# V2 projection with 128-row groups and staged copies, and the residual tile tracked in four chunks

**Profile.** One profiled execution on the slowest core, in us unless ns is written; L12 is line 12 of the kernel. 1 busy time (PEld: TensorE's weight loads), 2 busy tenths in 40 slices (PEclk: granted clock), 3 DMA queues, 4 the chain that ended last, 5 costly groups with the idle time before them and its releaser, 6 DMA issues.

```text
span 9047.4 us, 135672 instructions; the slowest of 8 cores (9009.7 to 9047.4 us)
## 1 busy us (share of the span) xinstructions
PE 6502.6 (72%) x35376; PEld 3239.7 (36%) x35808; DVE 4140.3 (46%) x7068; ACT 3029.6 (33%) x5877; POOL 563.7 (6%) x484
## 2 busy tenths in 40 slices
PE   0166787868687786877878686777868678786866
PEld 0023343434334343333434343343434334343433
DVE  0004546354454535545463544646354463635445
ACT  0005234242424423342342434334242433424242
POOL 0100101001010100101010010101001010100101
PEclk7577988889788887978888897888879788888978
DMA  9930313223132321413132131323223131322312
GB/s 128 132 134 34 131 71 112 98 75 140 43 122 74 108 103 70 145 38 126 71 113 102 71 144 45 120 75 112 94 79 140 47 121 72 112 94 80 135 52 98
DMA packets 126463, 873.85 MB, mean 97 GB/s; under 512 B 13216, under 2 KB 13344, under 8 KB 38112
## 3 DMA queue, kind: packets, MB, share of 16 engines
q1 hardware_dynamic: 106544, 753.20, 23.2%
q0 software_dynamic: 19152, 111.94, 6.4%
HBM read 876.33 MB, written 76.58 MB: 105 GB/s over the span
## 4 chain that ended last, share of the span: by engine, by line
PE 63%; DVE 17%; issue 7%; ACT 6%; another core or an unknown queue 3%; DMA 2%; POOL 1%; DVEq 0%; ACTq 0%; SPq 0%; POOLq 0%
PE bank L837 8%; PE bank L442 7%; PE bank L786 7%; PE bank L790 6%; PE bank L480 5%; PE bank L523 5%; PE bank L526 3%; PE bank L496 3%; PE bank L703 3%; DVE sb_arena L632 3%; PE bank L723 3%; PE bank L470 2%; PE bank L695 2%; PE bank L699 2%
## 5 line engine op out<-in xcount | busy, mean ns | idle before, releaser
L807 DVE SCALAR_TENSOR_TENSOR sb_arena<-bank,sb_pvec,sb_arena 128x510 f32<-128x510 f32 (+1 forms) x1536 | 1114.7, 747 | 84.2 <-DVE sb_arena L807 3.2
L503 DVE SCALAR_TENSOR_TENSOR sb_arena<-bank,sb_tabs 128x256 f32<-128x256 f32 (+1 forms) x1152 | 514.1, 453 | 1032.1 <-PE bank L496 852.6
L818 POOL TENSOR_TENSOR sb_arena<-sb_arena 128x512 bf16<-128x512 f32 x384 | 488.0, 1271 | 6935.8 <-PE bank L790 5075.3
L523 PE MATMUL bank<-sb_arena,sb_V 128*64 128x128 bf16 (+1 forms) x4096 | 729.1, 264 | 261.9 <-ACT sb_arena L505 241.7
L837 PE MATMUL bank<-sb_wbuf,sb_arena 128*128 128x512 bf16 x3008 | 702.5, 395 | 202.5 <-POOL sb_arena L818 199.1
L798 ACT ACTIVATE sb_arena<-bank,sb_pvec 128x512 f32<-128x512 f32 x768 | 560.5, 774 | 615.6 <-POOL sb_arena L818 241.3
L505 ACT ACTIVATE sb_arena<-sb_arena 128x256 bf16<-128x256 f32 (+1 forms) x1152 | 495.9, 439 | 761.0 <-DVE sb_arena L503 738.4
L526 PE MATMUL bank<-sb_arena,sb_ones_bf 128*64 128x128 bf16 (+1 forms) x4096 | 750.0, 270 | 0.0
L786 PE MATMUL bank<-sb_uT,sb_wbuf 128*128 128x512 bf16 x3008 | 727.0, 381 | 4.6 <-ACT sb_uT L757 0.9
L790 PE MATMUL bank<-sb_uT,sb_wbuf 128*128 128x512 bf16 x3008 | 725.4, 381 | 3.4
L442 PE MATMUL bank<-sb_uT,sb_wbuf 128*128 128x512 bf16 x3008 | 678.3, 382 | 11.9 <-ACT sb_uT L425 4.9
(11 more groups left out here) (110 smaller groups left out, 8666.5 us busy)
## 6 DMA issues: line engine op xcount, KB each, us to landing
sb_wbuf<-wsc SPq DMA_DIRECT2D x656, 1024.0 KB, 4.9
wsc<-wall POOLq DMA_DIRECT2D x41, 1024.0 KB, 75.6
sb_x1tok<-x POOLq DMA_DIRECT2D x16, 2048.0 KB, 14.7
sb_xst<-x SPq DMA_DIRECT2D x64, 512.0 KB, 6.2
y<-sb_x1tok POOLq DMA_DIRECT2D x16, 2048.0 KB, 8.1
sb_arena<-wada SPq DMA_DIRECT2D x12, 2048.0 KB, 8.9
sb_g12b<-gsc SPq DMA_DIRECT2D x4, 1024.0 KB
sb_lnbc<-lnp SPq DMA_DIRECT2D x1, 2048.0 KB, 29.4
```

Source lines behind the costliest of these rows:

```text
L503: ADD("dve", (lambda e, o_ap=o_ap, i_ap=i_ap, tb_ap=tb_ap: e.scalar_tensor_tensor(out=o_ap, in0=i_ap, scalar=0.125, in1=tb_ap, op0=ALU.mul ...
L523: ADD("pe", (lambda e: e.matmul(X_[rows, ocols], lhsT=vt[:, h * 64:(h + 1) * 64], rhs=pT_ap, start=st, stop=True, skip_group_check=True)), ...
L807: ADD("dve", (lambda e, PB=PB, dst=dst, ch=ch, k=k, sh=sh: e.scalar_tensor_tensor(out=dst[:, sh:T], in0=PB[:, 0:T - sh], scalar=pvec[:, PV ...
L818: ADD("pool", (lambda e: e.tensor_tensor(out=f_gT[:, pr, :], in0=gl, in1=cv, op=ALU.mult)), [gln, cvn], ["gT"])
```

**Starting point.**

| | before |
|---|---|
| time, median of 2 runs (lowest to highest) | 9041.35 us (9034.26 to 9048.43) |
| profiled execution: its time, its span | 9048.43 us, 9047.4 us |
| PE busy, matmuls | 6502.6 us (72%), 35376 |
| DVE busy | 4140.3 us (46%) |
| ACT busy | 3029.6 us (33%) |
| POOL busy | 563.7 us (6%) |
| chain that ended last, by engine | PE 63%, DVE 17%, issue 7%, ACT 6% |
| granted TensorE clock, slowest core | 0.838 |

**Reference program.**

```python
u = x * (1.0 + sc1) + sh1
proj = u @ w_in[l]
q, k, v, x_lru, lru_gate, gate_a, gate_r = jnp.split(proj, split_idx, axis=-1)
# groups (window, dilation): (128, 1), (512, 4), (2048, 16); v of the third one is V2
o_g, lse_g = dilated_window_attention(q[:, :, g], k[:, :, g], v[:, :, g], ...)
xr = causal_dwconv(x_lru, lru_conv_w[l], lru_conv_b[l])
h = rg_lru(xr, ...)
y_lru = (h * jax.nn.gelu(lru_gate)) @ w_proj_lru[l]
merged = jax.nn.sigmoid(gate_a) * y_attn + jax.nn.sigmoid(gate_r) * y_lru
x = layer_norm(ALPHA * x + g1 * (merged @ w_out[l]), ln1_g[l], ln1_b[l])
u2 = x * (1.0 + sc2) + sh2
# ... gated ConvFFN of u2, residual, second layer norm
```

**Patch.** The V2 projection takes 128 rows per group (every fourth token), ScalarE evicts each of the 4 groups into a staging tile in the arena, and 16 DMAs on SyncE's queue copy 32 partitions each from there to V2. x1tok has four names, x1t0 to x1t3, and is loaded and stored in four DMAs on GpSimd's queue. The output projection runs chunk by chunk, with both weight blocks at hand, and each chunk's layer norm is listed right behind it; the transposes that follow are done for chunks 0 and 1, then for chunks 2 and 3. The recurrence's copy to bf16 moves from ScalarE to GpSimd. The second layer norm has the same operations with the chunk's name in place of x1tok.

```diff
+        a_v2st = av(11264, 2048).rearrange("p (c n) -> p c n", c=4)
...
-                ADD("pool", (lambda e, tok0=tok0: e.dma_start(
-                    out=x1tok[:], in_=x_d[tok0:tok0 + T, :].rearrange("(j p) d -> p j d", p=P))),
-                    [], ["x1tok"], dma=True)
+                for j in range(4):
+                    ADD("pool", (lambda e, tok0=tok0, j=j: e.dma_start(
+                        out=x1tok[:, j, :], in_=x_d[tok0 + j * P:tok0 + (j + 1) * P, :])),
+                        [], ["x1t%d" % j], dma=True)
...
-                        for r in range(16):
+                        for c4 in range(4):
                             pb_, pbn = nbank()
                             for kc in range(KC):
-                                ADD("pe", (lambda e, kc=kc, r=r, pb_=pb_, wb_=wb_, w=w: e.matmul(
-                                    pb_[w * 32:(w + 1) * 32, :], lhsT=uT[:, kc, r:T:16], rhs=wb_[:, kc, :],
-                                    start=(kc == 0), stop=(kc == KC - 1), tile_position=(0, w * 32))), [wbn, "uT%d" % kc], [pbn])
-                            ADD("act", (lambda e, r=r, pb_=pb_, w=w: e.activation(
-                                out=V2[w * 32:(w + 1) * 32, r, :], in_=pb_[w * 32:(w + 1) * 32, :], func=AF.Copy)),
-                                [pbn, "V2_all"], ["V2"])
+                                ADD("pe", (lambda e, kc=kc, c4=c4, pb_=pb_, wb_=wb_: e.matmul(
+                                    pb_[:, :], lhsT=uT[:, kc, c4:T:4], rhs=wb_[:, kc, :],
+                                    start=(kc == 0), stop=(kc == KC - 1))), [wbn, "uT%d" % kc], [pbn])
+                            ADD("act", (lambda e, c4=c4, pb_=pb_: e.activation(out=a_v2st[:, c4, :], in_=pb_[:, :], func=AF.Copy)),
+                                [pbn], ["v2st%d" % c4])
+                            for sub in range(4):
+                                ADD("sp", (lambda e, c4=c4, sub=sub, w=w: e.dma_start(
+                                    out=V2[w * 32:(w + 1) * 32, c4 + 4 * sub, :], in_=a_v2st[sub:P:4, c4, :])),
+                                    ["v2st%d" % c4, "V2_all"], ["V2"], dma=True)
...
-                        ADD("act", (lambda e, xr=xr, xrb=xrb: e.activation(out=xrb, in_=xr, func=AF.Copy)), [xrn], [xrbn])
+                        ADD("pool", (lambda e, xr=xr, xrb=xrb: e.tensor_copy(out=xrb, in_=xr)), [xrn], [xrbn])
...
-                for nb in range(2):
-                    wb_, wbn = wblk(gctr); gctr += 1
-                    for j in range(4):
+                wbs = [wblk(gctr)]
+                wbs.append((wbuf[:, (gctr + 1) % NWB], "wb%d" % ((gctr + 1) % NWB)))
+                gctr += 2
+                for j in range(4):
+                    for nb in range(2):
+                        wb_, wbn = wbs[nb]
                         pb_, pbn = nbank()
...
-                            out=xs, in0=xs, scalar=ALPHA, in1=zt, op0=ALU.mult, op1=ALU.add)), [ztn, "x1tok"], ["x1tok"])
+                            out=xs, in0=xs, scalar=ALPHA, in1=zt, op0=ALU.mult, op1=ALU.add)), [ztn, "x1t%d" % j], ["x1t%d" % j])
...
-                for j in range(4):
                     layernorm(j, 0)
-                for kc in range(KC):
-                    pb_, pbn = nbank()
-                    for j in range(4):
...
-                    ADD("act", (lambda e, kc=kc, pb_=pb_, sq=sq: e.activation(
-                        out=uT[:, kc, :], in_=pb_[:, :], func=AF.Identity,
...
+                for pair in range(2):
+                    for kc in range(KC):
+                        pb_, pbn = nbank()
+                        for t_ in range(2):
+                            j = pair * 2 + t_
...
+                        ADD("act", (lambda e, kc=kc, pb_=pb_, sq=sq, pair=pair: e.activation(
+                            out=uT[:, kc, pair * 256:(pair + 1) * 256], in_=pb_[:, 0:256], func=AF.Identity,
...
                 for j in range(4):
                     layernorm(j, 2)
-                ADD("pool", (lambda e, tok0=tok0: e.dma_start(
-                    out=y_d[tok0:tok0 + T, :].rearrange("(j p) d -> p j d", p=P), in_=x1tok[:])),
-                    ["x1tok"], ["ystore"], dma=True)
+                    ADD("pool", (lambda e, tok0=tok0, j=j: e.dma_start(
+                        out=y_d[tok0 + j * P:tok0 + (j + 1) * P, :], in_=x1tok[:, j, :])),
+                        ["x1t%d" % j], ["ystore"], dma=True)
```

More of the change, by code:

```diff
@@ L298, in build_program @@
         s_stage = av(0, 8192, F32).rearrange("p (k n) -> p k n", k=KC)
-        M_BUFS = ["q%d_%d" % (g, hp) for g in range(3) for hp in range(HP)] + ["pT0", "pT1", "pT2", "pT3", "lt0", "lt1", "rec"]
+        M_BUFS = ["q%d_%d" % (g, hp) for g in range(3) for hp in range(HP)] + ["pT0", "pT1", "pT2", "pT3", "lt0", "lt1", "rec", "v2st0", "v2st1", "v2st2", "v2st3"]
         L_BUFS = ["%s%d" % (n_, i_) for n_ in ("xr", "th_r", "th_i", "a_", "s_", "hh", "gel", "xrb") for i_ in range(2)] + ["hgT"]
@@ L716, in build_program, with layernorm @@
                         ["sA", "sR"], ["mT"])
-                for nb in range(2):
-                    wb_, wbn = wblk(gctr); gctr += 1
-                    for j in range(4):
+                def layernorm(j, gi):
+                    for hf in range(2):
+                        ADD("dve", (lambda e, hf=hf: e.bn_stats(out=stats[:, hf, :], in_=x1tok[:, j, hf * 512:(hf + 1) * 512])),
+                            ["x1t%d" % j], ["stats"])
+                    ADD("dve", lambda e: e.bn_aggr(out=mv[:, 0:2], in_=stats[:].rearrange("p a b -> p (a b)")), ["stats"], ["mv"])
+                    ADD("act", lambda e: e.activation(out=mv[:, 2:3], in_=mv[:, 1:2], func=AF.Sqrt, bias=LN_EPS), ["mv"], ["mv"])
+                    ADD("dve", lambda e: e.reciprocal(out=mv[:, 3:4], in_=mv[:, 2:3]), ["mv"], ["mv"])
+                    ADD("dve", lambda e: e.scalar_tensor_tensor(out=x1tok[:, j, :], in0=x1tok[:, j, :], scalar=mv[:, 0:1],
+                                                                in1=lnbc[:, gi, :], op0=ALU.subtract, op1=ALU.mult),
+                        ["x1t%d" % j, "mv", "lnbc"], ["x1t%d" % j])
+                    ADD("dve", lambda e: e.scalar_tensor_tensor(out=x1tok[:, j, :], in0=x1tok[:, j, :], scalar=mv[:, 3:4],
+                                                                in1=lnbc[:, gi + 1, :], op0=ALU.mult, op1=ALU.add),
+                        ["x1t%d" % j, "mv", "lnbc"], ["x1t%d" % j])
+                wbs = [wblk(gctr)]
[4 more added lines that the diff above has]
+                        wb_, wbn = wbs[nb]
                         pb_, pbn = nbank()
@@ L725, in build_program @@
                                 start=(kc == 0), stop=(kc == KC - 1))), [wbn, "mT"], [pbn])
-                        zt = ztmp[:, (nb * 4 + j) % 2, :]
-                        ztn = "zt%d" % ((nb * 4 + j) % 2)
+                        zt = ztmp[:, nb, :]
+                        ztn = "zt%d" % nb
                         ADD("dve", (lambda e, pb_=pb_, zt=zt, nb=nb: e.tensor_tensor(
@@ L749, in build_program @@
-                for j in range(4):
-                    layernorm(j, 0)
-                for kc in range(KC):
-                    pb_, pbn = nbank()
-                    for j in range(4):
-                        ADD("pe", (lambda e, kc=kc, j=j, pb_=pb_: e.transpose(
-                            out=pb_[:, j * 128:(j + 1) * 128], in_=x1tok[:, j, kc * 128:(kc + 1) * 128], identity=ident[:])),
-                            ["x1tok", "ident"], [pbn])
-                    ADD("act", (lambda e, kc=kc, pb_=pb_, sq=sq: e.activation(
-                        out=uT[:, kc, :], in_=pb_[:, :], func=AF.Identity,
-                        scale=modfm[:, 24 + kc, sq:sq + 1], bias=modfm[:, 16 + kc, sq:sq + 1])),
-                        [pbn, "modfm"], ["uT%d" % kc])
+                            out=xs, in0=xs, scalar=ALPHA, in1=zt, op0=ALU.mult, op1=ALU.add)), [ztn, "x1t%d" % j], ["x1t%d" % j])
@@ new lines, in build_program @@
+                    layernorm(j, 0)
+                for pair in range(2):
[3 more added lines that the diff above has]
+                            j = pair * 2 + t_
+                            ADD("pe", (lambda e, kc=kc, j=j, t_=t_, pb_=pb_: e.transpose(
+                                out=pb_[:, t_ * 128:(t_ + 1) * 128], in_=x1tok[:, j, kc * 128:(kc + 1) * 128], identity=ident[:])),
+                                ["x1t%d" % j, "ident"], [pbn])
+                        ADD("act", (lambda e, kc=kc, pb_=pb_, sq=sq, pair=pair: e.activation(
+                            out=uT[:, kc, pair * 256:(pair + 1) * 256], in_=pb_[:, 0:256], func=AF.Identity,
+                            scale=modfm[:, 24 + kc, sq:sq + 1], bias=modfm[:, 16 + kc, sq:sq + 1])),
+                            [pbn, "modfm"], ["uT%d" % kc])
```

**Outcome.** Faster: a run takes 1.4% less time than it did.

The changed kernel is faster by 1.4%: the ratio of its time to that of the kernel before is 0.9861 (95% interval 0.9839 to 0.9884), about 126 us of 9041. The profiled execution took 8902.34 us, its span is 8901.3 us.

What follows compares the result with a forecast made beforehand. The prediction took TensorE to set the end in the three changed places of each of 16 windows. Its terms were 9041 - 178 (V2) - 48 (output projection, layer norm) + 20 (GpSimd copy) = 8835 us, stated as 8840, range 8740 to 9000.

Steps and rivals of the forecast that it cites:

- The mechanism: V2 projection: 16 DMAs write the one name V2, so each waits until the one before has landed.
- what the V2 projection keeps of its saving: V2 projection, per window: of 20.8 us less matmul time, 11.1 us remain; 178 us over 16 windows.
- the stand: TensorE before its first read of V2: it stands about 9.7 us a window, until the last copy lands.
- the rest of attention: Attention from the first read of V2 on: the forecast sum has no term for it.
- a step from copy to copy: Copies into V2: 1.6 us each, estimated from a small store whose dependent DMA starts 1.44 us later.
- the first landing: First copy into V2: lands some 5.6 us after the projection begins, after one group, its eviction and a shared queue.
- Output projection and layer norm: Output projection and first layer norm: 3 us a window less, 48 us in all, half of the transposes leaving the tail.
- VectorE's work, not its start: Layer norm after the output projection: VectorE starts some 12 us sooner per chunk, but its end moves only about 1 us.
- The copy on GpSimd: Recurrence's copy to bf16, moved to GpSimd: may cost 20 us in all.

**Why the prediction was right in kind and wrong in size.**

Forecast were 201 us less, about 8840 us; measured were 126 us less (ratio 0.9861).

**The mechanism was right: the copies chain, and the chain eats the saving.** The main cause of the small gain is the one name V2. Larger row groups take 21.2 us of matmuls a window off the chain, 339 us in all; TensorE then stands 236.3 us waiting for the last copy. With a name for each of the 16 copies and nothing else changed, the wait is gone and the kernel took 8670 us, 0.960 of the time before.

**The step that failed is what the V2 projection keeps of its saving: 11.1 us a window were forecast, 178 us in all, and 3.0 us were left, some 47 us.** Two things were wrong in it: the stand, given as 9.7 us and measured as 15.0, and the rest of attention, put at nothing and measured as 3.2 us more.

**The stand.** The prediction took 1.6 us for a step from copy to copy, from a small store whose dependent DMA started 1.44 us later; the step is 1.82 us, and over 15 steps that is 3.3 us. The rest is in the start of the chain and in a few longer steps: the first copy was issued 2.8 us after the projection began and the last landed after 33.9 us, where 5.6 us was assumed for the first landing and 29.6 us for the last. TensorE was also ready for V2 some 0.8 us sooner than assumed (34.1 us after the start less 15.05 us of standing is 19.1, not 19.9). The Trainium skill's page "DMA: Bandwidth & Descriptors" (Anatomy of one DMA) gives about 2.0 us of fixed cost for a DMA, dominated by the wait for the completion rather than by set-up; its fit is for the GpSimd path. The trace's 1.8 us from issue to landing on SyncE's queue comes near it, and with 16 names the copies, which do not wait for one another, were issued 0.6 us apart, so that the larger part of the 1.8 us is not set-up here either.

**Attention after the stand was not in the sum.** The prediction moved the rest of attention, from the first read of V2 on, as a block. It grew by 3.2 us a window, about 52 us. The view by stretches shows one window of the kernel before (until V2 is read; the rest) and then one of the changed kernel; the third number from the end is the granted clock, before the DMA share and GB/s:

```profile
4915.00:4927.20 12.20, 9.51 (x69) 5.77 (x70) 4.42 (x10) 7.22 (x17) 0.00 (x0) 0.57 0.25 88
4927.20:5004.50 77.30, 62.78 (x701) 42.41 (x702) 39.65 (x68) 36.56 (x97) 0.00 (x0) 0.76 0.01 2
```
```profile
4826.20:4852.80 26.60, 9.06 (x62) 5.40 (x63) 4.60 (x11) 7.93 (x19) 0.00 (x0) 0.54 0.05 18
4852.80:4932.30 79.50, 65.14 (x700) 44.09 (x701) 39.24 (x67) 36.26 (x95) 0.00 (x0) 0.72 0.04 15
```

The same work runs longer at a lower clock. Over all windows its mean granted clock is 0.79 before, 0.73 in the changed kernel and 0.77 with 16 names for V2. A line of this stage's time against its granted clock, fitted to the windows of the kernel before, meets the mean of each other kernel within 0.5 us: the lower clock goes with the whole of the loss, and nothing is left for the transfers that moved into the stage.

The clock records also show what goes with the stand. They have two levels, 1.2 and 2.4 GHz, and at the first read of V2 the clock was at the lower one in 109 of 118 windows before and in all 120 of the changed kernel. It then stayed there for a median of 3.5 us more in the kernel before and 3.5 us with 16 names for V2, but for 12.3 us in the changed kernel and in the kernel before with the V2 part of the change alone, where TensorE had just stood for 15 us. In all the stage spent 31.5 us a window at the lower level before, 41.6 us in the changed kernel and 34.2 us with the 16 names. What sets the clock of a single window is not shown: in the kernel before this stage already took from 70.9 us at 0.83 to 80.5 us at 0.69, and with nothing changed but the residual tile's names, loads and stores its mean was 1.6 us above that of the kernel before.

**Output projection and layer norm: right in kind, too small.** Predicted were 3 us a window, measured 4.4, and the 1.1 us in the down-projection and at the window's end were not foreseen; the second layer norm has the same operations, but with a name for each chunk VectorE need no longer wait for its own write to another one. With only the four names and the loads and stores in four, 0.8 us of this came; which of the two gives it is not shown. The forecast that VectorE's work, not its start, sets the end there held: in the windows read, its last step ended 1.9 us sooner, counted from the first matmul (about 1 us was forecast), and the transposes left on the chain took 3.0 us less. With the V2 projection taken back, the rest of the change alone made the kernel 0.7% faster (8968 us against 9032), so it is the steadier part of the gain.

**The copy on GpSimd cost little.** 20 us were set aside, without a row behind them. It takes 613 ns against 621 on ScalarE, and TensorE's wait for it fell from 667.6 us in all to 656.8. The recurrence did take 0.8 us a window more, 13 us, but it took 0.7 us more with the V2 part alone, which leaves this copy on ScalarE, and 0.3 us more with the copy on GpSimd and the V2 projection of before. Why it grows with the V2 part was not tried.

Taken together, 131 us less than forecast from V2, 40 us more from the output projection, layer norms and window's end and 7 us less lost in the recurrence make 117 us of gain out of the 201, near the 126 measured. The errors had opposite signs, and it is luck that the time came nearer to the forecast than the term of V2 did.

**What stays open.** The V2 part alone gave about 12 us and the rest alone about 65 us, measured in another series than the two together, which gave 126 us. By the means over windows 1.3 us a window of the difference lies in attention and the rest in pieces of 0.5 us or less; which of it is the clock's and which the kernel's was not tried.

**What to carry to other kernels.**

Where waits are derived from buffer names, a name that several DMAs write makes them a chain: here 16 copies that could be issued 0.6 us apart went at 1.82 us each. Before a saving on one engine is counted, find the first reader of the result and ask when the last piece lands; the saving is only worth what lies before that moment. And splitting one name into four helped most where the order of the work let another engine use the early pieces: 4.4 us a window of that stage with the new order, 1.9 us without it, where the whole kernel took 9035 us against 9032.

**What the hardware showed.**

A 32 KB copy within SBUF on SyncE's queue took 1.8 us from issue to landing, against 5.0 us for the 1 MB weight blocks. The rest of attention, the same instructions in every window, took from 70.9 us (granted clock 0.83) to 83.8 us (0.62) in one profiled execution of the changed kernel: a spread larger than most effects looked for here, so that a stage's mean over all windows and cores is needed where one window would mislead. After TensorE had stood 15 us for V2, its clock came back from 1.2 to 2.4 GHz a median of 12.3 us after it took up work on V2, against 3.5 to 3.7 us in the kernels where it had not stood.
